# Transposing the normed rows by a DMA on SyncE's queue in place of TensorE, in a six-pass kernel on eight cores

## The diff under test

The eight TensorE transposes of a norm group are replaced by one DMA with `transpose=True` on SyncE's queue, which writes the group's columns of `xnT` directly. VectorE multiplies these columns by the norm's weights in place in SBUF. ScalarE waits for the DMA where it waited for the transposes, before it overwrites `xnt`. SyncE also waits until the tile that lay in the same `xnT` buffer has been read. TensorE's waits that kept the shared PSUM bank `QT` free are dropped or replaced. The diff, cut to its core:

```diff
     s, c = G % 2, G % 8
     act.wait_ge(*V.S["xld%d" % s](G))
     if G >= 2:
-        act.wait_ge(*V.S["xnt_tr"](G - 2))
+        act.wait_ge(*V.S["xtr%d" % s](G - 2))
     act.activation(V.xnt[s][:, :], V.xld[s][:, :], AF.Square, scale=1.0 / 32.0,
                    accum_out=V.ss[:, c:c + 1]).then_inc(*V.S["sumsq"].tick(G))
 
...
     act.activation(V.xnt[s][:, :], V.xld[s][:, :], AF.Copy, scale=V.rstd[:, c:c + 1]).then_inc(*V.S["xn"].tick(G))
 
 
-def norm_transpose_pe(V, pe, p, g):
+def tile_read(V, eng, n):
+
+    p, t = divmod(n, V.NT)
+    if V.kinds[p] == "ffn":
+        eng.wait_ge(*V.S["up"](n * NF + NF - 1))
+    else:
+        eng.wait_ge(*V.S["e_vg_mm" if V.kinds[p] == "even" else "o_mo"](4 * t + 3))
+
+
+def norm_transpose_sp(V, sp, p, g):
+
     p, g = p + g // V.NG, g % V.NG
     G = p * V.NG + g
-    s = G % 2
-    pe.wait_ge(*V.S["xn"](G))
-    if G == 0:
-        pe.wait_ge(*V.S["ident"](0))
-    pt = V.QT
-    ins = None
-    for k in range(8):
-        ins = pe.transpose(pt[:, k * 128:(k + 1) * 128], V.xnt[s][:, k * 128:(k + 1) * 128], V.ident[:, :])
-    ins.then_inc(*V.S["xnt_tr"].tick(G))
+    s, j = G % 2, g % 4
+    n = p * V.NT + g // 4
+    sp.wait_ge(*V.S["xn"](G))
+    if n >= 3:
+        tile_read(V, sp, n - 3)
+    sp.dma_start(out=V.xnT[n % 3][:, :, j * 128:(j + 1) * 128], in_=V.xnt[s][:, :],
+                 transpose=True).then_inc(*V.S["xtr%d" % s].tick(G, 16))
 
 
 def norm_gain_dve(V, dve, p, g):
     p, g = p + g // V.NG, g % V.NG
     G = p * V.NG + g
     t, j = divmod(g, 4)
-    dve.wait_ge(*V.S["xnt_tr"](G))
+    dve.wait_ge(*V.S["xtr%d" % (G % 2)](G))
     if G == 0:
         dve.wait_ge(*V.S["gains"](0))
     xnT = V.xnT[(p * V.NT + t) % 3]
-    dve.tensor_tensor(xnT[:, :, j * 128:(j + 1) * 128], V.QT.rearrange("p (k t) -> p k t", k=8),
+    dve.tensor_tensor(xnT[:, :, j * 128:(j + 1) * 128], xnT[:, :, j * 128:(j + 1) * 128],
                       V.gains[:, p, :].unsqueeze(2).broadcast_to([128, 8, 128]),
                       ALU.mult).then_inc(*V.S["xnT"].tick(G))
 
...
         norm_load_sp(V, sp, p, 1)
         sp.dma_start(out=V.gains[:, :, :], in_=V.C["gains"]).then_inc(*V.S["gains"].tick(0, 16))
         norm_load_sp(V, sp, p, 2)
+        norm_transpose_sp(V, sp, p, 0)
         norm_load_sp(V, sp, p, 3)
+        for j in range(1, 4):
+            norm_transpose_sp(V, sp, p, j)
     if p == 5:
         sp.dma_start(out=V.grow[:, :], in_=V.final_norm.partition_broadcast(128)).then_inc(*V.S["grow"].tick(0, 16))
     for t in range(V.NT):
...
         res_load_sp(V, sp, p, 4 * t + 1)
         if nb[0]:
             norm_load_sp(V, sp, *nb[2])
+            norm_transpose_sp(V, sp, *nb[0])
             norm_load_sp(V, sp, *nb[3])
+            for j in range(1, 4):
+                norm_transpose_sp(V, sp, *nb[j])
         if end:
             next_consts_sp(V, sp, p)
             if scale:
...
             for k in range(8):
                 ins = pe.matmul(V.Q[2 + idx % 2][:, :], w[:, k, 1, c], xnT[:, k, :], start=(k == 0), stop=(k == 7))
             ins.then_inc(*V.S["up"].tick(n))
-            nb = norm_next(V, p, t, idx - 2)
-            if nb:
-                pe.wait_ge(*V.S["xnT"](nb[0] * V.NG + nb[1] - 1))
-                norm_transpose_pe(V, pe, *nb)
         for j in range(4):
             G = p * V.NG + 4 * t + j
             for dh in range(2):
...
             norm_load_sp(V, sp, q, s + 8 - V.NG)
         if s < V.NG:
             res_load_sp(V, sp, p, s)
+        if s + 8 < V.NG + (4 if q else 0):
+            norm_transpose_sp(V, sp, p, s + 8)
         if s >= 1:
             res_store_sp(V, sp, p, s - 1)
     if p == V.passes[-1]:
...
                                 start=True, stop=True)
             ins.then_inc(*V.S["e_sg"].tick(s))
 
-            if s == 0:
-                pe.wait_ge(*V.S["xnT"](p * V.NG + min(8, V.NG) - 1))
-            elif s + 7 < V.NG + more:
-                pe.wait_ge(*V.S["xnT"](p * V.NG + s + 7))
             for h in range(4):
                 pe.transpose(V.QT[:, h * 128:(h + 1) * 128], V.kT[b][:, h, cl], V.ident[:, :])
             for h in range(2):
...
                 ins.then_inc(*V.S["down"].tick((p * V.NG + s - 1, dh)))
         if s < V.NG and nxt:
             even_units_pe(V, pe, p, t + 1, c, [3])
-        if s + 8 < V.NG + more:
-            if s == 0:
-                pe.wait_ge(*V.S["e_kpad"](s))
-            norm_transpose_pe(V, pe, p, s + 8)
 
 
 def even_act(V, act, p):
...
         g = s + 10
         if 4 < g < V.NG + more:
             norm_load_sp(V, sp, p, g)
+        if 4 <= s + 8 < V.NG + more:
+            norm_transpose_sp(V, sp, p, s + 8)
         if s >= LAG - 1 and s - LAG + 1 < V.NG:
             res_load_sp(V, sp, p, s - LAG + 1)
         if s >= LAG:
...
                 ins = pe.matmul(V.Q[7][:, h * 128:(h + 1) * 128], V.okT[b][:, h, cl], V.oqT[b][:, h, cl],
                                 start=True, stop=True)
             ins.then_inc(*V.S["o_s"].tick(s))
-        if 0 <= s + 7 < V.NG + more:
-            pe.wait_ge(*V.S["xnT"](N0 + s + 7))
         if chunk:
 
-            if s + 7 >= V.NG + more:
+            if s >= 3:
                 pe.wait_ge(*V.S["o_oTm"](s - 3))
             for h in range(4):
                 ins = pe.transpose(V.QT[:, h * 128:(h + 1) * 128], V.okT[b][:, h, cl], V.ident[:, :])
...
                 ins = pe.matmul(V.Q[h // 2][:, (h % 2) * 129:(h % 2) * 129 + 129], V.kw[:, h, :], V.vtok[:, h, :],
                                 start=True, stop=True)
             ins.then_inc(*V.S["o_u"].tick(s))
-        if 4 <= s + 8 < V.NG + more:
-            if chunk:
-                pe.wait_ge(*V.S["o_kw"](s))
-            if s >= 2:
-                pe.wait_ge(*V.S["o_oTm"](s - 2))
-            norm_transpose_pe(V, pe, p, s + 8)
         for x in ring_heads(V, s):
             ring_pe(V, pe, p, x)
         late = ring_late(V, s)
```

More of the change, by code:

```diff
@@ L484, in ffn_pe @@
     wgs, wds = ("w0g%d", "w0d%d") if p == 0 else ("wg%d", "wd%d")
[L485 to L489, removed]
     dgrp = {a: i for i, (a, b) in enumerate(DG)}
@@ L599, in even_sp @@
         norm_load_sp(V, sp, p, j)
+        if j >= 6:
+            norm_transpose_sp(V, sp, p, j - 2)
+    for j in range(max(4, V.NG - 2 if V.NG < 8 else 6), min(8, V.NG)):
+        norm_transpose_sp(V, sp, p, j)
     q = p + 1 if p + 1 in V.passes else None
@@ L677, in even_pe @@
 def even_pe(V, pe, p):
-    more = 4 if p + 1 in V.passes else 0
     prev = []
     pe.wait_ge(*V.S["xnT"](p * V.NG + 3))
+    pe.wait_ge(*V.S["ident"](0))
     for c in range(4):
@@ L687, in even_pe @@
             prev.append(u)
-        if 4 + c < V.NG:
-            pe.wait_ge(*V.S["xnT"](p * V.NG + 3 + c))
-            norm_transpose_pe(V, pe, p, 4 + c)
     for s in range(V.NG + 1):
```

## The program it belongs to

```
D_MODEL = 1024; BATCH = 8; SEQ = 4096; DEPTH = 2; D_FF = 2816

def rmsnorm(x, w):
    xf = x.astype(jnp.float32)
    y = xf * lax.rsqrt(jnp.mean(xf * xf, axis=-1, keepdims=True) + EPS)
    return (y * w.astype(jnp.float32)).astype(x.dtype)

def swiglu(x, w_gu, w_down):
    g, u = jnp.split(x @ w_gu, 2, axis=-1)
    return (jax.nn.silu(g) * u) @ w_down

def reference(x, ...):
    h = x
    for layer in range(DEPTH):
        h = h + 0.5 * swiglu(rmsnorm(h, ffn1_norm[layer]), ffn1_wgu[layer], ffn1_wd[layer])
        hn = rmsnorm(h, mix_norm[layer])
        if layer % 2 == 0:
            h = h + even_mixer(hn, ...)   # retention and gated linear attention, chunks of 128 and 64
        else:
            h = h + odd_mixer(hn, ...)    # gated LRU scan and mLSTM, chunks of 128
        h = h + 0.5 * swiglu(rmsnorm(h, ffn2_norm[layer]), ffn2_wgu[layer], ffn2_wd[layer])
    return rmsnorm(h, final_norm)
```

## Baseline

| what | value |
|---|---|
| time, median of 3 | 5344.61 us (5339.18 to 5557.23) |
| profiled execution's own time | 5344.66 us |
| its span, slowest core | 5343.1 us (all cores 5311.5 to 5343.1) |
| TensorE (PE) busy | 4987.1 us, 93% |
| VectorE (DVE) busy | 1847.7 us, 35% |
| ScalarE (ACT) busy | 1583.3 us, 30% |
| GpSimd (POOL) busy | 884.5 us, 17% |
| PE busy, 1720 to 2650 us (pass 2) | 927.29 of 930 us, granted clock 1.00 |
| PE busy, 3570 to 4390 us (pass 4) | 606.79 of 820 us, granted clock 0.84 |
| share of PE in the chain that ended last | 78% |

### Its profile

One profiled execution on the slowest core, in us unless ns is written; L12 is line 12 of the kernel. 1 busy time (PEld: TensorE's weight loads), 2 busy tenths in 40 slices (PEclk: granted clock), 3 DMA queues, 4 the chain that ended last, 5 costly groups with the idle time before them and its releaser, 6 DMA issues.

```text
span 5343.1 us, 71196 instructions; the slowest of 8 cores (5311.5 to 5343.1 us)
## 1 busy us (share of the span) xinstructions
PE 4987.1 (93%) x25136; PEld 2323.5 (43%) x25136; DVE 1847.7 (35%) x3003; ACT 1583.3 (30%) x3159; POOL 884.5 (17%) x1085
## 2 busy tenths in 40 slices
PE   6999999898998999999999999997777769999999
PEld 3444444344444444444444444443333334444444
DVE  1222222565664222222222222236776742222222
ACT  2111111255554211111111111126666532222221
POOL 1000000344444000000100000023444430000000
PEclk9999999999999999999999999997888889999999
DMA  9534445322224855334821111240121153111111
GB/s 170 97 84 93 84 80 124 112 76 80 76 80 131 181 106 98 91 89 102 204 82 48 48 52 60 71 114 33 56 72 64 64 163 118 52 48 48 48 56 48
DMA packets 130148, 467.44 MB, mean 87 GB/s; under 512 B 18072, under 2 KB 30376, under 8 KB 127016
## 3 DMA queue, kind: packets, MB, share of 16 engines
q1 hardware_dynamic: 89224, 313.93, 17.4%
q0 software_dynamic: 40576, 148.94, 15.6%
HBM read 445.56 MB, written 166.25 MB: 115 GB/s over the span
## 4 chain that ended last, share of the span: by engine, by line
PE 78%; DVE 6%; DMA 5%; issue 4%; ACT 4%; POOL 1%; SPq 1%; another core or an unknown queue 0%; DVEq 0%; ACTq 0%; POOLq 0%
PE PA L505 22%; PE PB L510 22%; PE PC L528 21%; DMA xld<-hA 2%; PE PA L814 2%; PE PC L1266 2%; PE PB L628 1%; PE PD L196 1%; DVE tA L1669 1%; DMA hA<-xres 1%; DMA stage<-e_w_out 1%; DMA wg<-ffn_wgu 1%; PE PB L717 1%; PE PB L648 1%; ACT oTm L1506 1%
## 5 line engine op out<-in xcount | busy, mean ns | idle before, releaser
L505 PE MATMUL PA<-xnT,wg 128*128 128x512 bf16 x5632 | 1334.7, 380 | 7.1 <-DMA wg<-ffn_wgu 3.1
L510 PE MATMUL PB<-xnT,wg 128*128 128x512 bf16 x5632 | 1332.5, 379 | 0.0
L528 PE MATMUL PC<-wd,hT 128*128 128x512 bf16 x5632 | 1225.8, 380 | 16.4 <-DMA wd<-ffn_wd 14.1
L430 ACT ACTIVATE sil<-PA 128x512 f32<-128x512 f32 x704 | 420.1, 597 | 2624.9 <-PE PA L505 2610.6
L460 DVE TENSOR_TENSOR hT<-sil,PB 128x512 bf16<-128x512 f32 x704 | 483.9, 687 | 1849.9 <-PE PB L510 1825.0
L528 PEld LDWEIGHTS PC<-wd,hT 128*128 128x128 bf16 x5632 | 551.3, 98 | 685.7 <-issue 24.9
L510 PEld LDWEIGHTS PB<-xnT,wg 128*128 128x128 bf16 x5632 | 551.8, 98 | 666.9 <-issue 4.4
L505 PEld LDWEIGHTS PA<-xnT,wg 128*128 128x128 bf16 x5632 | 546.3, 98 | 645.5 <-issue 13.5
L164 POOL TENSOR_SCALAR ms<-ss 128x1 f32<-128x1 f32 x224 | 56.8, 254 | 3239.6 <-ACT xnt L158 2768.3
L472 DVE SCALAR_TENSOR_TENSOR xres<-PC,xres 128x512 f32<-128x512 f32 x256 | 176.5, 691 | 1015.8 <-PE PC L528 900.0
L158 ACT ACTIVATE xnt<-xld 128x1024 bf16<-128x1024 f32 x192 | 201.6, 1050 | 167.8 <-DMA xld<-hA 143.7
(11 more groups left out here) (266 smaller groups left out, 4131.8 us busy)
## 6 DMA issues: line engine op xcount, KB each, us to landing
hA<-xres SPq DMA_DIRECT2D x96, 512.0 KB, 2.9
xld<-hA SPq DMA_DIRECT2D x96, 512.0 KB, 4.6
xres<-hA SPq DMA_DIRECT2D x96, 512.0 KB, 4.2
wgu_bf<-ffn_wgu POOLq DMA_DIRECT2D x24, 1408.0 KB, 16.4
hB<-xres SPq DMA_DIRECT2D x64, 512.0 KB, 2.9
xld<-hB SPq DMA_DIRECT2D x64, 512.0 KB, 4.0
xres<-hB SPq DMA_DIRECT2D x64, 512.0 KB, 4.6
wg<-wgu_bf POOLq DMA_DIRECT2D x30, 1024.0 KB, 18.2
```

The costliest lines, as they stand in the source:

```text
L430: act.activation(V.sil[idx % 2][:, :], V.Q[idx % 2][:, :], AF.Silu).then_inc(*V.S["silu"].tick(n))
L505: ins = pe.matmul(V.Q[idx % 2][:, :], w[:, k, 0, c], xnT[:, k, :], start=(k == 0), stop=(k == 7))
L510: ins = pe.matmul(V.Q[2 + idx % 2][:, :], w[:, k, 1, c], xnT[:, k, :], start=(k == 0), stop=(k == 7))
L528: ins = pe.matmul(V.Q[4 + dh][:, :], V.hT[:, f, j * 128:(j + 1) * 128], V.wd[:, f, dh * 512:(dh + 1) * 512], start=(f == 0), stop=(f == NF ...
```

## Timing with the edit

Slower: a run takes 3.9% more time than it did.

The change made the kernel slower: the ratio of its time to that of the kernel before is 1.0392, 95% interval 1.0312 to 1.0472. The profiled execution took 5541.71 us where that of before took 5344.66 us; the spans of the slowest cores are 5540.2 and 5343.1 us, 197 us apart.

A forecast was written before the change was run, and what follows sets the result against it. TensorE was taken to bound the kernel; 86 us saved on transposes less 10 us for the start and collisions gave 76 us, so 5344 - 76 = 5268 us, range 5225 to 5420 us.

The forecast's parts named there:

- What bounds the kernel: TensorE bounds the kernel where the change acts: in pass 2 it is busy for 927 of 930 us.
- what the removed work was worth: Eight transposes taken off TensorE per norm group were claimed to save 0.45 us a group, as most of their length overlaps.
- That this holds for all 192 groups: The 0.45 us saving was counted for all 192 norm groups, nearly all of it on the path.
- the 86 us: Predicted total saving on TensorE over the whole kernel: 192 norm groups times 0.45 us.
- The price of the added DMA: A 256 KB transposing DMA after each scaling was estimated at 3 to 7 us, mostly hidden.
- 10 us were given back for all collisions: Allowance of 10 us for the kernel's start and for groups colliding with casts or weight loads.
- some 6.5 us could pass before TensorE waits: Slack claimed after each group's scaling, before a later VectorE multiplication delays TensorE's matmuls: some 6.5 us.
- The slower outcome that the prediction allowed for: 12 us DMAs hold TensorE 5.5 us in some 124 feed-forward groups: about 5940 us; slower by over 2% had chance 0.23.

## Looking back

### Why the prediction was wrong

The predicted time was 5268 us in a range of 5225 to 5420; the kernel took 5541.71 us, with a ratio of 1.0392 to before.

**What bounds the kernel, and what the removed work was worth: right in the feed-forward passes.** The prediction took 0.45 us of TensorE per norm group. A feed-forward tile of four groups in which TensorE didn't wait went from 115.7 to 114.0 us, 0.43 us per group.

**That this holds for all 192 groups: wrong for the 64 in the mixers' passes.** The stretch from the last tile of pass 0 through the even mixer went from 861.1 to 870.7 us, with one wait of 17.9 us in it; that of the odd mixer from 937.3 to 952.9 us, with one of 5.8 us. Some 28 of the 86 us were counted in these two and none came: without such waits, by the median of the eight cores, they went from 848.2 to 848.8 us and from 936.8 to 946.6 us. Operations of VectorE and GpSimd became slower there. Of the even mixer, the multiplication by the norm's weights, which now has both inputs in SBUF, min, median and max ns, in the kernel before and in the changed one:

```profile
L208 DVE TENSOR_TENSOR xnT<-PD,gains x31: 1210/1224/1225, 1011.4 to 1650.5; 128x1024 bf16<-128x1024 bf16 x31
```

```profile
L216 DVE TENSOR_TENSOR xnT<-xnT,gains x32: 1214/2052/2845, 1055.2 to 1692.9; 128x1024 bf16<-128x1024 bf16 x32
```

In the odd mixer this multiplication took 1.22 us either way, but another operation of VectorE became longer (busy us, mean ns), before and after:

```profile
L1681 DVE SCALAR_TENSOR_TENSOR mA<-mub,pack,mA 128x512 f32<-128x512 f32 x96 | 83.7, 873 | 7.2 <-DVE mA L1681 0.5
...
L1675 DVE SCALAR_TENSOR_TENSOR mA<-mub,pack,mA 128x512 f32<-128x512 f32 x96 | 99.8, 1041 | 7.2 <-DVE mA L1675 0.5
```

That is 16.1 us more, and GpSimd's multiplication of `Cst` went from 1059 to 1563 ns in the mean. That the mixers lost their saving to these slower operations is argued from the durations; no run put the multiplication in place back by itself.

**The price of the added DMA: this is the step that failed.** It was sized by the prediction at 3 to 7 us from the median landing of plain loads, 4.6 us, and 10 us were given back for all collisions. The median was right (4.2 us), and so was the reading that some 6.5 us could pass before TensorE waits: tiles whose transposing DMAs landed within 6.1 us took the undisturbed 114.0 us. But a median says nothing of a DMA that others in flight hold up. 44 of the 192 had casts (copies of weights from f32 to bf16 within HBM) or loads of weights in flight, and these landed after up to 41.6 us. The product that VectorE makes for TensorE stands behind the multiplication and came late: 15 such waits of TensorE, 228.9 us in all, against none before, and the start of the kernel, where the first transposing DMAs run against the loads of the first weights, took 55.8 in place of 28.7 us. 229 and 27 us stood in the place of the 10.

**The main cause of the measured outcome** is that a DMA with little slack was put on the path of TensorE while the casts and weight loads of GpSimd's queue use the same DMA engines. Moving the casts alone, with the transposing DMAs kept, took the kernel from 5541.71 to 5431.21 us and TensorE's waits for the product from 228.9 to 91.6 us; pass 2, which has 29 of the 45 casts, had grown by 153 us and lost 111 of them. With the casts at the new places in both kernels, transposing by DMA still costs 1.2%, some 62 us: the start takes 27 us more, pass 2 29 us and the mixers' stretches 24 us, against some 18 us less in the other feed-forward passes. What was not run is a kernel free of the weight loads too: that the start and the waits left are due to them is argued from the landings, not shown, and of the mixers' 24 us such waits are only 11.

**The slower outcome that the prediction allowed for** was a DMA of 12 us in every one of 124 groups, 5940 us. The direction was right and the shape wrong: 148 of the 192 DMAs landed within 6.1 us, and 15 waits of 0.9 to 34.0 us reached TensorE.

**What didn't cause it.** Lateness needs no transposing: added to the kernel before, a plain copy of the same bytes to HBM in 1024 pieces at the same places landed after up to 68.0 us. The size of the casts' packets is a minor part at most: cut to a sixteenth or less, they left the ratio at 1.0360, where it had been 1.0392. Open is by how much each of the two remaining parts counts, the transposing DMA's 1024 packets that each take a turn (beside weight loads some 89 of them started per us, which is 11.5 us for all), and the near standstill beside two or more casts, in which a plain copy of 128 packets took up to 33.2 us as well. Nor do the runs show why 3 of the 11 transposing DMAs beside two or three casts landed after less than 6 us.

**The lower clock after the waits** was not in the prediction. In pass 2 TensorE was busy 925.62 us with 251 fewer recorded matmuls, against 925.64 us before: the mean granted clock was 0.93 in place of 1.00 (0.56 in the stretch of one wait of 33 us), and this took back there what the removed transposes had given.

### What to carry to other kernels

Price a new DMA by the latest landing of its neighbours on the same engines in the stretch where it will run, not by the median of the whole span; the kernel before already had a plain load that took 27.4 us with casts in flight, and lost nothing by it, since it is issued early. Work that moves from an engine to a DMA turns a fixed time into a spread one, so it needs a place in the order with slack for the worst case, or the bulk transfers have to be kept out of its way. Here only casting at other times recovered half the loss, while the gain to be had was 1.7 us per tile of 115.7.

### What the runs showed of the hardware

Two queues took turns about packet by packet: 89 packets of 256 bytes and 89 of 4 KB per us. The DMA of small packets paid for it: beside plain loads that also have 4 KB packets the same weight loads had moved only some 50 packets per us (48 to 53, from 4618 to 4625 us). In the 33 us of the shown wait the DMA engines moved 50 GB/s at a busy share of 0.88, against 141 GB/s at 0.75 in the 35 us ahead of it.

VectorE's multiplication of 128x1024 took 1.22 us from PSUM in the even mixer, where GpSimd is busy, and 2.05 us at the median, up to 2.85 us, with both inputs in SBUF; in the feed-forward pass 3 and in the odd mixer it took 1.22 us either way. The Trainium skill (SBUF — State Buffer, Who interferes with whom) says that a VectorE instruction with two SBUF inputs contends with a GpSimd instruction that reads SBUF; the durations in the even mixer agree, and GpSimd's addition of two 512-element rows there also went from 1270 to 1393 ns in the mean. In the odd mixer the multiplication kept its 1.22 us and GpSimd's multiplication of `Cst`, which overlaps it, went from 1059 to 1563 ns.
